# The first scan turn's front parts and a last token block moved into the projection, and w_ada's slices loaded first: a hybrid encoder layer on eight cores

### Which function is being tuned?

```python
mod = silu(c) @ w_ada + b_ada                      # six vectors: shift, scale, gate, twice
h = rms_norm(x, g) * (1 + sc1) + sh1
proj = h @ w_in                                    # 5376 columns: 1792 RWKV, then q, k, v, gates
xs = p + (p_prev - p) * mu                         # token shift over the RWKV rows p
decay = exp(-exp(-softplus(-(w0 + tanh(xw) @ w_up)) - 0.5)); a = sigmoid(a0 + xa @ a_up)
kk = heads(k * k_k); kk *= rsqrt(max(sum(kk * kk), 1e-24)); k = k * (1 + (a - 1) * k_a)
S_t = S_{t-1} (diag(w_t) - kk_t^T (a_t kk_t)) + v_t^T k_t ;  o_t = S_t r_t       # the scan
x += g1 * ((sig(h W_gr) * (RWKV7(h) W_br_r) + sig(h W_ga) * (BandAttn(h) W_br_a)) @ w_out)
x += g2 * (relu(modulated(x) @ w_ff1)^2 @ w_ff2);  y = rms_norm(x)
```

### What was edited?

The nine MIXED tiles get their last token block in the projection: 45 units instead of 36, and nine blocks fewer beside the scan. The slots of the first quarters of turns 1 to 9 fall away, so that 52 blocks have 52 slots. The front parts of turn 1 are made in the projection's loop, from unit 28 on, on rows loaded back at ROWS_AT and in PSUM banks of the first norm (x_ps). Their tiles lie at fixed addresses. w_ada's first five slices are loaded ahead of everything on SyncE's queue, the vectors on ScalarE's; real_tiles and the up-projections have semaphores of their own and come later. Squares, normalisation, splits and weight tiles of the start are put in another order, and tile 2 is split in two halves, so that the first product can begin on the first four k tiles.

```diff
-MIXED = [(rt, WHOLE[:-1]) for rt in range(4, 13)]
-LATE_MIXED = [(rt, WHOLE[-1:]) for rt in (*range(4, 13), 0, 1, 2, 3, 13)]
+MIXED = [(rt, WHOLE) for rt in range(4, 13)]
+LATE_MIXED = [(rt, WHOLE[-1:]) for rt in (0, 1, 2, 3, 13)]
+ROWS_AT = 28
+FRONT_AT = {"pe": {31: ("ss",), 32: ("wa",), 36: ("kn",)}, "act": {30: ("tanh",), 34: ("tz",), 38: ("W",)},
+            "dve": {32: ("ssm",), 33: ("z",), 35: ("sig",), 36: ("scan0",), 37: ("scan1",), 38: ("kkn",), 40: ("kap",), 41: ("bh",), 42: ("kh",)}}
...
 build_first_norm, SyncE
-                for name, n in VECS:
-                    sp.dma_start(vec_rows ...).then_inc(loaded, 16)
-                for name, r in CROWS.items():
-                    sp.dma_start(c_rows ...).then_inc(loaded, 16)
-                for s in range(FIRST_SL):
-                    if s == 1:
-                        sp.dma_start(k.wa_up[0:64, :], k.w_lora_up).then_inc(loaded, 16)
-                        sp.dma_start(k.wa_up[64:128, :], k.a_lora_up).then_inc(loaded, 16)
-                        sp.dma_start(k.g_up[:, :], k.g_lora_up).then_inc(loaded, 16)
-                        sp.dma_start(k.real[:, :], k.real_tiles).then_inc(loaded, 16)
+                for s in range(m.NW):
                     m.load(sp, s)
+                load_x(sp, 0)
+                load_x(sp, 1)
+                for s in range(m.NW, FIRST_SL):
+                    m.load(sp, s)
+                sp.dma_start(k.real[:, :], k.real_tiles).then_inc(real_loaded, 16)
+                load_x(sp, 2)
+                load_w(sp, 0)
+                load_w(sp, 1)
+                load_x(sp, 3)
+                sp.dma_start(k.wa_up ...), (k.wa_up ...), (k.g_up ...)   # up_loaded
                 load_x(sp, 4)
+                load_w(sp, 2)
                 load_x(sp, 5)
-                load_w(sp, 2)
                 load_x(sp, 6)
                 for g in range(len(units) + 1):
                     for t in at(LOAD_AT, g):
                         load_x(sp, t)
+                    if g == ROWS_AT:
+                        sp.wait_ge(multiplied, 3 * WT)
+                        split_s.wait(sp, "lo", N)
+                        sp.wait_ge(xT_stored, 16 * 3)
+                        for j in range(2):
+                            sp.wait_ge(stored[j], 16 * ((WT + 1 - j) // 2))
+                        w.load_rows(sp, 1, slice(0, T))
...
 TensorE
                     m.turn(pe, s)
-                    if s in (0, 1):
-                        turn(s)
+                    if s == FIRST_SL - 2:
+                        turn(0)
+                        turn(1)
                 for t in range(2, FILL):
                     turn(t)
                 for g in range(len(units)):
                     for t in at(TURN_AT, g):
                         turn(t)
+                    for part in FRONT_AT["pe"].get(g, ()):
+                        w.tensor_front(pe, 1, part)
                     products(g)
...
 ScalarE (after the change, in order)
+                the 15 vectors' and the table's loads; ext; tanh
+                keep(0) to keep(4); squares(0); squares(1); keep(5) to keep(7)
+                make_hi(0); affine(0); squares(2); affine(1); affine(2); make_hi(1); squares(3); squares(4)
-                (before) affine(0); affine(1); squares(4); affine(2), with all else done between the keeps
 VectorE (after the change, in order)
+                add_bias(0) to add_bias(4); normed(0); normed(1); add_bias(5) to add_bias(7); gain and shift
+                make_lo(0); split(0); normed(2); split(1); split(2) in two halves; make_lo(1); normed(3); normed(4)
-                (before) normed(2), make_lo(0), normed(3), make_lo(1) between the last add_bias; split(0), split(1), split(2); normed(4)
...
 BesideScan, build_rwkv
         self.slots = [(turn, q) for turn in range(1, LAST) for q in range(4) if q or turn + 1 < OWN_TURN]
+        self.slots = [(turn, q) for turn, q in self.slots if q or turn > len(self.slots) - self.nblocks]
...
                 beside.load(sp, 0)
                 beside.load(sp, 1)
-                w.load_rows(sp, 1, *rows(1))
                 beside.load(sp, 2)
                 sp.dma_start(w.state_rows_in ...)
                 for turn in turns:
...
                     w.load_rows(sp, turn + 1, *rows(turn + 1))
...
                 beside.make_hi(act, 0)
                 beside.make_hi(act, 1)
-                for part in ("tanh", "tz", "W"):
-                    w.scalar_front(act, 1, part)
...
-                for part in ("ssm", "z", "sig", "scan0", "scan1", "kkn", "kap", "bh", "kh"):
-                    w.vector_front(dve, 1, part)
...
                 pool.memset(w.S[:], 0.0).then_inc(w.cleared, 1)
-                for part in ("kk", "kn", "k2"):
-                    w.pool_front(pool, 1, part)
                 beside.make_lo(pool, 0)
                 beside.make_lo(pool, 1)
...
-                for part in ("ss", "wa", "kn"):
-                    w.tensor_front(pe, 1, part)
                 pe.wait_ge(w.cleared, 1)
```

More of the change, by code:

```diff
@@ L163, in add_mixed, with __init__, take @@
     return dve.scalar_tensor_tensor(out=out, in0=out, scalar=mu, in1=now, op0=ALU.mult, op1=ALU.add)
+EARLY_AT = 78656
+ROOM_AT = EARLY_AT + 2 * KD * KEY0 * 4
+class Map:
+    def __init__(self, nc, start, held=None):
+        self.nc, self.next, self.held, self.size = nc, start, held, 0
+    def take(self, name, shape, dt=F32):
+        size = int(np.prod(shape[1:])) * 4
+        if self.held and self.next < self.held[1] and self.next + size > self.held[0]:
+            self.next = self.held[1]
+        t = self.nc.alloc_sbuf_tensor_at(name, list(shape), dt, offset=self.next)
+        self.next += -(-size // 32) * 32
+        return t
 class Modulation:
@@ L406, in _ @@
                     rstd(t)
+                for part in ("kk", "kn", "k2"):
+                    w.pool_front(pool, 1, part)
             @block.tensor
@@ L484, in keep_rows @@
                 def keep_rows(g):
-                    w = blocks[units[g][1]][1]
+                    width = blocks[units[g][1]][1]
                     act.wait_ge(multiplied, g + 1)
@@ L497, in _ @@
                 act.activation(m.tnh, k.cvec[:, 0:2 * KD], ACT.Tanh, scale=0.5).then_inc(tanh_done, 1)
+                for s in range(5):
+                    m.keep(act, s)
                 squares(0)
@@ L519, in _ @@
                 affine(0)
+                squares(2)
                 affine(1)
+                affine(2)
+                make_hi(1)
+                squares(3)
                 squares(4)
-                affine(2)
                 for g in range(len(units) + 1):
@@ L531, in _ @@
                         squares(t)
+                    for part in FRONT_AT["act"].get(g, ()):
+                        w.scalar_front(act, 1, part)
                 act.wait_ge(xT_stored, 16 * 3)
@@ L558, in mix @@
                     n, b = units[g]
-                    c0, w = blocks[b]
+                    c0, width = blocks[b]
                     rt, u = MIXED[n][0], g % 2
-                    o, now = out[:, u, 0:w], unmixed[:, u, 0:w]
+                    o, now = out[:, u, 0:width], unmixed[:, u, 0:width]
                     if g >= 2:
@@ L600, in _ @@
                 dve.tensor_tensor(k.gain1[:, :, :], k.gain1[:, :, :], bc(k.vec[:, r:r + 8], 2), ALU.mult).then_inc(v, 1)
-                for t in range(FILL):
-                    split(t)
+                make_lo(0)
+                split(0)
+                normed(2)
+                split(1)
+                split(2)
+                make_lo(1)
+                normed(3)
                 normed(4)
@@ L612, in _ @@
                         normed(t)
+                    if g == min(FRONT_AT["dve"]):
+                        dve.memset(w.W[1][:, :, 0:1], 1.0)
+                    for part in FRONT_AT["dve"].get(g, ()):
+                        w.vector_front(dve, 1, part)
 class Projection:
@@ L622, in build_projection, with __init__ @@
 def build_projection(nc, k, pj):
-    assert k.blocks_of == WHOLE[:-1]
+    assert k.blocks_of == WHOLE
 class BesideScan:
     ADA = PASSES // KD
-    def __init__(self, ctx, nc, k, banks):
+    def __init__(self, ctx, nc, k, banks, room):
         self.k, self.banks = k, banks
-        self.slots = [(turn, q) for turn in range(1, LAST) for q in range(4) if q or turn + 1 < OWN_TURN]
         self.tiles = LATE_MIXED + PLAIN
@@ new lines, in steps @@
+            return Steps(self.stack, nc, name, order, left_out, LAST)
+        self.xs, self.W = [None, sb("rows_mixed1", (P, RT, T))], [None, sb("decays1", (P, NP * CH, C + 1))]
+        self.kap, self.kh, self.bh = ([None, sb(f"{n}1")] for n in ("kap", "kh", "bh"))
+        self.z = sb("decay_and_a", (P, 2 * NP, T))
+        self.kk, self.sq, self.L, self.Wi, self.t, self.b = (sb(n) for n in ("kk", "kk_squares", "log_decays", "inverse_decays", "k2", "kk_a"))
+        self.front_room = (ROOM_AT, room.next)
```

159 lines of the change are left out of this document (88 added, 71 removed).

### What did one profiled run look like?

The page is one execution under the profiler, slowest core; times in us unless marked ns, Lnnn a source line. Parts: engine busy times, 40 slices in busy tenths (PEclk is TensorE's granted clock), DMA queues, the critical chain, the costliest instruction groups (busy, mean ns, idle before and its releaser), DMA issues. The chain is left out here.

```text
span 1510.4 us, 44330 instructions; the slowest of 8 cores (1494.6 to 1510.4 us)
## 1 busy us (share of the span) xinstructions
PE 1323.7 (88%) x19809; PEld 1193.2 (79%) x19809; DVE 766.5 (51%) x1688; ACT 521.8 (35%) x1153; POOL 346.7 (23%) x304
## 2 busy tenths in 40 slices
PE   3599996699999999999999999977545895999997
PEld 2498996688888898888988888876543685999996
DVE  0464532565565543545544445553536763666564
ACT  1573521133333332333333323312113743444333
POOL 2000000443343432533424422321001301000001
PEclk9699998699999999999999999998766998999998
DMA  8552212222221222221222234424145353555550
GB/s 236 159 168 95 75 61 82 58 70 70 66 84 55 72 61 59 83 59 53 78 60 73 72 107 112 126 73 72 13 128 174 86 178 99 139 165 160 164 167 32
DMA packets 219801, 149.05 MB, mean 99 GB/s; under 512 B 14182, under 2 KB 211156, under 8 KB 219612
## 3 DMA queue, kind: packets, MB, share of 16 engines
q1 hardware_dynamic: 164192, 106.27, 25.1%
q10 hardware_dynamic: 55420, 39.95, 9.0%
HBM read 123.85 MB, written 22.35 MB: 97 GB/s over the span
## 5 line engine op out<-in xcount | busy, mean ns | idle before, releaser
L681 POOL TENSOR_TENSOR w_lo<-w_raw,w_hi 128x1024 fp32r<-128x1024 f32 x42 | 102.2, 2434 | 186.2 <-ACT w_hi L676 176.6
L704 PE MATMUL wkv_front<-h_hi_late,w_hi 128*128 128x400 f32 (+1 forms) x400 | 138.8, 347 | 0.0
L704 PE MATMUL wkv_front<-h_hi_late,w_lo 128*128 128x400 f32 (+1 forms) x400 | 138.0, 345 | 0.0
L704 PE MATMUL wkv_front<-h_lo_late,w_hi 128*128 128x400 f32 (+1 forms) x400 | 136.7, 342 | 0.0
L2232 DVE TENSOR_TENSOR ff_lo<-ff_raw,ff_hi 128x1024 fp32r<-128x1024 f32 x64 | 78.4, 1225 | 41.3 <-ACT ff_hi L2181 41.3
L1942 PE MATMUL ff_ps<-h_hi,ff_hi 128*128 128x288 f32 x256 | 77.9, 304 | 13.9 <-DVE h_lo L2248 13.9
L2181 ACT ACTIVATE ff_hi<-ff_raw 128x1024 fp32r<-128x1024 f32 x64 | 67.5, 1054 | 55.1 <-PE ff_ps L1942 48.9
L704 PEld LDWEIGHTS wkv_front<-h_hi_late,w_hi 128*128 128x128 f32 x400 | 75.4, 188 | 5.8
L704 PEld LDWEIGHTS wkv_front<-h_hi_late,w_lo 128*128 128x128 f32 x400 | 75.4, 188 | 5.2
L1269 DVE TENSOR_TENSOR wkv_one_power<-wkv_x,two_identities 128x256 f32<-128x256 f32 x136 | 56.6, 419 | 44.6 <-PE wkv_y L1127 29.4
L704 PEld LDWEIGHTS wkv_front<-h_lo_late,w_hi 128*128 128x128 f32 x400 | 75.3, 188 | 4.1
(11 more groups left out here) (336 smaller groups left out, 3629.6 us busy)
## 6 DMA issues: line engine op xcount, KB each, us to landing
ff_raw<-in_w_ff SPq DMA_DIRECT2D x64, 512.0 KB, 4.2
w_raw<-in_w_in ACTq DMA_DIRECT2D x41, 512.0 KB, 4.3
w_raw<-in_w_ada SPq DMA_DIRECT2D x22, 512.0 KB, 5.5
ada_w<-in_w_ada SPq DMA_DIRECT2D x8, 1024.0 KB, 15.8
rows_mixed<-keep_proj SPq DMA_DIRECT2D x14, 576.0 KB, 4.2
x_rows<-in_x_window SPq DMA_DIRECT2D x12, 512.0 KB, 4.0
w_raw<-in_w_in SPq DMA_DIRECT2D x10, 512.0 KB, 5.6
proj_mixed<-in_w_ada SPq DMA_DIRECT2D x10, 512.0 KB, 4.6
```

Of the source, the lines that this page charges most:

```text
L681: pool.tensor_tensor(self.lo[:, n % 2], self.raw[:, n % 2], self.hi[:, n % 2].bitcast(F32), ALU.subtract).then_inc(self.lo_made, 1)
L704: mm = pe.matmul(self.bank(g)[:, 0:w], weights[:, n % 2, kk, :], h[:, kk, :], start=(kk == 0 and j == 0), stop=last)
```

### What were the times without the change?

| | |
|---|---|
| median of 3 runs | 1508.32 us (1505.72 to 1512.56) |
| the profiled execution | 1512.07 us, span of its slowest core 1510.4 |
| spans of the 8 cores | 1494.6 to 1510.4 us |
| TensorE busy (matmuls) | 1323.7 us, 88% |
| VectorE, ScalarE, GpSimd busy | 766.5, 521.8, 346.7 us |
| moved by DMA | 149.05 MB |

### What was predicted before the run?

TensorE's own issue bounds 68 to 858 us except the hole, so gains come from start and hole. Terms -6 +39.4 +3.2 +0.4 -19.5 -39.2 give -22: 1490 from the profiled execution, 1487 from the median; range 1475 to 1498.

### Faster or slower?

The kernel now needs 1.0% less time.

| | kernel before | changed kernel |
|---|---|---|
| median of the runs | 1508.32 us | 1494.51 us (1491.42 to 1497.43) |
| the profiled execution | 1512.07 us, span 1510.4 | 1494.51 us, span 1492.8 |
| mean span of the 8 cores | 1503.0 us | 1485.3 us |

The ratio of the times is 0.9897, 95% interval 0.988 to 0.9913. The changed kernel was timed twice more, each time beside runs of the kernel before on the same chip: 0.9877 (0.9861 to 0.9893) and 0.9916 (0.989 to 0.9942). The gain is about 1%, 13.8 us between the medians, where 21 were forecast. Medians and ratios leave out the executions in which the cores of one die ran longer at a lower clock.

A forecast was written before the change was run, and what follows sets the result against it.

The forecast's parts named there:

- rival (a): Less gain: last slice at 39.7, start gives -3, rows of turn 2 late; sum -14.5, 1494 us; chance 0.18.
- signs of being wrong: A 2 us stop ahead of the product on power, front parts holding up projection units, or first product still near 68.
- The start, "about -6 us": Before the first product: last slice and affine come earlier, first product at 61.6 to 62 instead of 68.05; bounds 0 and -12.
- From the first product to the end: Behind the start: the sum carries the start's -6 us in full to the end of the kernel.
- The projection, +42.6 with the front parts: Projection: nine more units cost +39.4 us, turn 1's front parts +3.2 on TensorE, the rest hidden.
- The hole and turn 1, -19.5: Barrier to turn 1's product on power: 25.5 us against 44.98, with turn 2's rows the next wait; bounds -15 to -25.
- Turns 2 to 9, -39.2: Scan: eight turns without a block in the first quarter, -4.9 us each; bounds -4.4 to -5.2 a turn.
- Turns 10 to 13, not in the sum: Later scan turns: the prediction had no term for them, forecast difference 0.
- (b): More gain: turn(3) doesn't wait and turn 2's rows are early; sum -33, 1475 us; chance 0.13.
- (c): Hole not shortened: the wait for turn 2's rows replaces the front chain in full; sum -5, 1503 us; chance 0.08.
- (d): Slower: first quarters of turns 1 to 9 wait for VectorE, clock falls, 3.6 us a turn; +10, 1518 us; chance 0.05.
- The second queue for the vectors: Start: vectors on ScalarE's queue beside the slices; by the skill's rule they share engines and the start gains less.

The follow-up runs named there:

- masks_first: The changed kernel with GpSimd building its masks ahead of the first two roots instead of behind them; 0.9881 of the kernel before, 1485.2 us.
- old_start: The changed kernel with the start of the kernel before (orders of loads, squares, normalisations, splits, weight tiles; tile 2 split whole); 0.9927 of the kernel before.
- turn3_late: The changed kernel with the transposes and split of tile 3 ahead of unit 1 instead of unit 0; 0.9949 of the kernel before.
- both_mended: rows_kk_first plus masks_first, the first two normalisations ahead of add_bias(4), and tiles 3 to 6 one unit later; 0.984 of the kernel before.
- all_mended: rows_ahead_of_weights with the start of both_mended, but tiles 5 and 6 at units 5 and 6; 0.9856 of the kernel before.
- rows_first: The changed kernel with SyncE asking for turn 2's rows ahead of the third weight tile instead of behind it; 0.9851 of the kernel before.
- rows_ahead_of_weights: rows_kk_first with turn 2's rows asked for ahead of all three weight tiles of the scan; 0.984 of the kernel before, 1479.8 us.
- rows_kk_first: rows_first with GpSimd making kk and its squares of turn 2 ahead of the two w_lo; 0.9835 of the kernel before.

### Why was the prediction right and where it was wrong?

The direction was right, and 1494.5 lies in the range, but it is the time of rival (a), 1494, not the forecast's 1487. Of the prediction's own signs of being wrong none came in full: no stop of 2 us stands ahead of a product on power, no front part holds up a unit, and the first product, at 65.6, lies between the 62 forecast and the 68 of before. Step by step:

- **The start, "about -6 us", is the step that failed.** The first product came at 65.6 and not at 62. Also, the 6 us were counted from core 5 of one execution, 68.05, where the mean of its cores is 67.1 and the three other kernels with the old start have 65.6 to 66.1. So the term, taken at -6, measured 0 in the whole time, within 0.3%. "The modulation then takes as long as before ... the affine begins at G = 44" left out two things. The last slice landed at 39.2 to 42.2 us on the eight cores, not at 36.5. On core 0 the stream ran nearly as forecast, 219 GB/s up to 15 us (287 less the 3.5 us ahead of the first bytes) and 289 from 15 to 36, but then only 67 from 36 to 39, and the last slice landed at 39.73; the other cores moved 190 to 217 GB/s up to 15 us. And GpSimd's masks, which no step of the prediction named, began only behind the products of slice 5, took 9.9 us (39.66 to 49.54 on core 0) and held the affine for 2.0 to 2.8 us on seven cores. The rest of the chain was right: 16.9 us from the affine to the first product on every core (forecast 17.6), with tile 3's transposes in front of it.
- **From the first product to the end** the sum let every microsecond through. masks_first bears that out for a first product near the forecast's: 62.7, and unit 9 at 107.8, where old_start has 65.6 and 111.0. Earlier than that it does not hold: turn3_late, both_mended and all_mended have the first product at 57.3 to 59.1, and unit 9 at 112.5, 107.3 and 109.8.
- **Rival (a)** named its conditions nearly to the number (last slice 39.7, affine 47.5, first product 65). Its other half, the rows of turn 2 4.5 us late, did not come. That the medians still differ by 13.8, near its 14.5, is luck: the mean spans of the profiled executions differ by 17.7, where the forecast has 21.7 (the start 3.4 short, turns 10 to 13 2.5 longer, turns 2 to 9 and the hole 1.7 better), and the profiled execution of before ran 3.75 above its kernel's median.
- **The projection, +42.6 with the front parts.** +42.7 from unit 9 on, on every core the same. The front parts stand in it with 0.95, 1.16 and 1.09 us.
- **The hole and turn 1, -19.5.** -19.9. The sums of squares came 18.3 us after the barrier (17.0 to 19.3), as worked out; from there to the product on power it was 8.2 on core 0, not 7.2. rows_first shows that the cause, the place of the load behind load(2), was the right one.
- **Turns 2 to 9, -39.2.** -40.5 in all. The size of one turn was not 4.9 evenly: on core 5 the eight are shorter by 2.4 to 7.3.
- **Turns 10 to 13, not in the sum: +2.5.** All of it is turn 13, 45.5 to 51.9 us before and 48.7 to 51.8 after, over the cores; its mean is 47.9 in the one execution of before, and 49.2 to 51.2 in all thirteen others, which have the moved block. On core 0 TensorE's longest wait there, 2.8 us, has no releaser in the profile. It was not studied.
- **Rivals (b), (c) and (d)** did not come. (b) needed a turn(3) that does not wait; turn3_late made one and lost the gain again in the projection. (c)'s wait stayed at 12.58 us. For (d), the granted clock in turns 2 to 9 of core 0 is 1.00, and no first quarter there has a wait of 0.2 us on any core. The Trainium skill, "TensorE: Matmul & The Clock Gate", section "HAM oscillation", has a wait that recurs in each round of a loop put the array back to the low clock each time; no such wait came here, and the trace agrees for the single wait of 12.58, behind which the sums of squares took 1.87 us, and 1.05 where the wait was 0.16.
- **The second queue for the vectors.** With the vectors on ScalarE's queue, beside the slices on SyncE's, their transposes came at 14.6 to 18.3 us over the cores (before 14.9 to 19.2), and the first 15 us moved 190 to 219 GB/s, not 287. The Trainium skill, "DMA: Bandwidth & Descriptors", section "Issuing engines are not separate DMA queues", says that loads issued by different engines run on the same 16 DMA engines, so that a second queue saves issue time only. The runs agree as far as they go; no kernel moved the vectors alone.

What stays open: what sets the length of the first nine units when they begin early, and the wait in turn 13.

### What carries over to other kernels?

A step that comes earlier is worth what the next meeting point of its chains lets through: before a gain at the start is carried to the end, find the first place behind it where another chain (here the weight and token tiles of the first nine units) arrives, and cost that chain from its own start. When loads are put in a new order, follow every engine's queue behind them, the idle engines too: GpSimd's constants, which cost nothing as long as the first tile came early, became the gate. And where a wait is worked out to come next, moving the one load that ends it is the experiment to make first; here that load, with GpSimd's kk moved ahead too, gave nearly as much again as the whole change (0.9916 to 0.984).

### What did the runs show of the hardware?

A load of 576 KB of rows took 4.3 us from its issue to its first use when it was issued first (rows_ahead_of_weights), and 8.4 behind two loads of 512 KB issued just ahead of it on the same queue (rows_kk_first). A wait of 4.71 us in the middle of a full projection (turn3_late) took the granted clock of the 12 us around it to 0.72; the matmuls of 384 columns behind it were issued at 0.32 us instead of 0.17 for some 4 us.
